# Adding the rows of 23 expert steps in DRAM by indexed transfers, and the last step's rows by 0/1 matrices on TensorE

**Profile.** One profiled execution on the slowest core, in us unless ns is written; L12 is line 12 of the kernel. 1 busy time (PEld: TensorE's weight loads), 2 busy tenths in 40 slices (PEclk: granted clock), 3 DMA queues, 4 the chain that ended last, 5 costly groups with the idle time before them and its releaser, 6 DMA issues. The chain is left out here.

```text
span 1131.5 us, 15113 instructions
## 1 busy us (share of the span) xinstructions
PE 1054.8 (93%) x4912; PEld 484.1 (43%) x4912; DVE 609.3 (54%) x1344; ACT 420.8 (37%) x956; POOL 122.7 (11%) x196
## 2 busy tenths in 40 slices
PE   5899989999999998979999999988999999999945
PEld 2564433344455445644444444444333333333312
DVE  2500799999899999767675343344132232232246
ACT  5421853540595623666776222121111111111113
POOL 0302000000000031330000000011011111111042
PEclk9999999999999997799999999989899999999988
DMA  9703516620500040653000121147579496478248
GB/s 340 245 9 96 224 45 257 223 78 0 112 1 1 1 129 26 186 163 79 1 1 24 50 78 52 68 188 309 216 270 396 176 410 232 176 275 317 88 169 328
DMA packets 72565, 170.83 MB, mean 151 GB/s; under 512 B 26567, under 2 KB 43063, under 8 KB 62121
## 3 DMA queue, kind: packets, MB, share of 16 engines
q1 hardware_dynamic: 57996, 122.79, 30.7%
q0 software_dynamic: 14496, 47.12, 11.5%
HBM read 237.20 MB, written 23.91 MB: 231 GB/s over the span
## 5 line engine op out<-in xcount | busy, mean ns | idle before, releaser
L1509 PE MATMUL psum<-mem 128*64 128x512 f32 x768 | 172.1, 601 | 3.7 <-DMA mem<-in_w_exp_up 2.6
L1009 PE MATMUL psum<-mem 128*128 128x512 f32 (+1 forms) x384 | 147.8, 541 | 1.4 <-DVE mem L2074 0.8
L1029 PE MATMUL psum<-mem 128*128 128x512 f32 x320 | 140.7, 595 | 0.0
L1398 PE MATMUL psum<-mem 128*128 128x512 f32 x256 | 113.1, 595 | 0.7 <-issue 0.7
L1009 PEld LDWEIGHTS psum<-mem 128*128 128x128 f32 x384 | 71.7, 190 | 68.9 <-issue 58.8
L1509 PEld LDWEIGHTS psum<-mem 128*64 128x64 f32 x768 | 53.8, 138 | 103.9 <-issue 100.0
L1029 PEld LDWEIGHTS psum<-mem 128*128 128x128 f32 x320 | 59.9, 190 | 77.6 <-issue 76.3
L1533 PE MATMUL psum<-mem 128*64 128x512 f32 x384 | 87.6, 598 | 2.4 <-DVE mem L2607 2.4
L2615 DVE TENSOR_TENSOR mem<-psum,mem 128x256 f32<-128x256 f32 x24 | 10.2, 424 | 143.2 <-ACT mem L2014 143.2
L2170 DVE TENSOR_SCALAR_CACHE_REDUCE marks<-mem,top_try_low 128x384 uint16<-128x384 uint16 (+2 forms) x96 | 84.5, 942 | 0.6
L2605 DVE SCALAR_TENSOR_TENSOR mem<-psum,mem 128x1024 f32<-128x1024 f32 x24 | 30.8, 1284 | 90.8 <-PE psum L1533 90.8
(11 more groups left out here) (409 smaller groups left out, 1395.3 us busy)
## 6 DMA issues: line engine op xcount, KB each, us to landing
mem<-in_w_exp_gate SPq DMA_DIRECT2D x48, 1024.0 KB
mem<-in_w_exp_up SPq DMA_DIRECT2D x48, 1024.0 KB
mem<-in_w_exp_down SPq DMA_DIRECT2D x48, 1024.0 KB
mem<-in_w_ada SPq DMA_DIRECT2D x24, 1024.0 KB, 15.0
y_of_slot<-mem POOLq DMA_DIRECT2D x24, 512.0 KB, 4.1
mem<-in_x_prompt SPq DMA_DIRECT2D x16, 512.0 KB, 4.6
mem<-in_w_in SPq DMA_DIRECT2D x3, 2048.0 KB, 7.6
h_rows<-mem POOLq DMA_DIRECT2D x8, 512.0 KB, 2.9
```

The lines of the kernel that those rows point to most:

```text
L1009: mm = pe.matmul(bank[0:rows(i), 0:width], h_t[:, k, cols(i)], w[:, k, 0:width], start=(k == 0), stop=(k == KT - 1))
L1029: mm = pe.matmul(bank[:, 0:n_t], w[:, k, c0:c0 + P], h_t[:, k, t0:t0 + n_t], start=(k == 0), stop=(k == KT - 1))
L1398: mm = pe.matmul(psum[0:r, 2 * (p % 2) + c, :], mix_t[:, k, cols(i)], w_out[:, k, c * 512:(c + 1) * 512], start=(k == 0), stop=(k == KT - 1))
L1509: mm = pe.matmul(psum[half_rows(half), 2 + u, :].rearrange("p (n f) -> p n f", n=2), x_slot_t[:, u, k, half_rows(half)], gate_up_w[2 * u + ...
```

**Timings so far.**

| | before |
|---|---|
| median of three runs | 1132.53 us |
| lowest, highest | 1132.12, 1135.09 us |
| span of the profiled execution (no other time of it is recorded) | 1131.5 us |
| TensorE busy | 1054.8 us (93%) |
| VectorE busy | 609.3 us (54%) |
| ScalarE busy | 420.8 us (37%) |
| GpSimd busy | 122.7 us (11%) |
| expert loop, first matmul to the last `down` | 777.8 to 1081.1 us |
| from there to the end | 50.4 us |

**Computes.**

```python
def hmoe(h, ...):
    ...                                    # the group with the largest logit, then its 2 best experts
    weights = pg * we / jnp.sum(we, axis=-1, keepdims=True)
    eid = grp * EXPERTS_PER_GROUP + ei
    gates = jnp.sum(jax.nn.one_hot(eid, N_EXPERTS, dtype=jnp.float32) * weights[..., None], axis=-2)
    out = jnp.zeros_like(h)
    for e in range(N_EXPERTS):
        a = jax.nn.silu(h @ w_eg[e]) * (h @ w_eu[e])
        out = out + gates[..., e:e + 1].astype(h.dtype) * (a @ w_ed[e])
    return out

    x = x + g_a * (mix @ w_out)
    h2 = modulate(rms_norm(x, norm2_g), sh_m, sc_m)
    x = x + g_m * hmoe(h2, ...)
    ...
    y_prompt = rms_norm(xp, final_norm_g)
    y_sample = rms_norm(xs, final_norm_g)
```

**Modification.** The rows of the slots are no longer kept apart in DRAM. `y_dram` has one row for each token; prompt rows start as the residual `x1` (stored tile by tile as it is made), the sample rows as zeros. For steps 0 to 22 GpSimd adds the step's rows to the tokens' rows in DRAM by two indexed transfers with an add, 64 rows each, each waiting until the one before it is complete. Empty slots go to spare rows. Once the 46 adds are complete, nine plain transfers read the rows back. The rows of step 23 stay in `y_rows`; for each tile TensorE multiplies them by a matrix of zeros and ones (`token_hot`), and the sum with the read rows is made on VectorE or, for three tiles, on TensorE. `keep_y` and the hand-over around it work in two pieces of 512 columns. The order of the tiles in the tail begins with tile 0. Token numbers are counted from 1, with 0 for an empty slot, so `h2_rows` has a row of zeros ahead.

```diff
-    h2_dram = nc.dram_tensor("h2_rows", (TOK, D), F32, kind="Internal").ap()
-    y_of_slot = nc.dram_tensor("y_of_slot", (SLOTS, D), F32, kind="Internal").ap()
+    h2_dram = nc.dram_tensor("h2_rows", (1 + TOK, D), F32, kind="Internal").ap()
+    y_dram = nc.dram_tensor("y_rows_of_tokens", (TOK + BLK, D), F32, kind="Internal").ap()
...
-        TAIL_ORDER = (8, 0, 1, 2, 3, 4, 5, 6, 7)
-        TAIL_PE = (1, 3, 5, 6)
+        TAIL_ORDER = (0, NT, *range(1, NT))
+        TAIL_PE = (2, 4, 6)
...
+            def store_x1(p):
+                i = OUT_ORDER[p]
+                sp.wait_ge(s_x1, 2 * (p + 1))
+                if i < NT:
+                    sp.dma_start(y_dram[i * P:(i + 1) * P, :], x1[:, i, :]).then_inc(s_y_init, 16)
...
+            sp.wait_ge(s_down, 2 * (STEPS - 1))
+            sp.wait_ge(s_y_added, 32 * (STEPS - 1))
+            for i in TAIL_ORDER:
+                sp.dma_start(y_a[0:rows(i), i, :], y_dram[i * P:i * P + rows(i), :]).then_inc(s_yp[i], 16)
...
+            pool.wait_ge(s_zero_rows, 16 * (2 + BLK // NS))
+            pool.wait_ge(s_y_init, 16 * NT)
...
-                if j >= GATHERED_BEFORE:
-                    stored = j - GATHERED_BEFORE
-                    pool.wait_ge(s_y_rows, stored + 1)
-                    pool.dma_start(y_of_slot[stored * P:(stored + 1) * P, :], y_rows[:, stored % 2, :]).then_inc(s_ys[stored % 2], 16)
-            pool.wait_ge(s_ys[0], 16 * (STEPS // 2))
-            pool.wait_ge(s_ys[1], 16 * (STEPS // 2))
-            pool.wait_ge(s_routed, SLOTS_KNOWN)
-            for i in TAIL_ORDER:
-                r = rows(i)
-                for n, y in enumerate((y_a, y_b)):
-                    at_pair = slot_i[0:r, n * TILES + i:n * TILES + i + 1]
-                    pool.indirect_dma_start(y[0:r, i, :], None, y_of_slot, bass.IndirectOffsetOnAxis(at_pair, axis=0)).then_inc(s_yp[i], 16)
+                done = j - GATHERED_BEFORE
+                if 0 <= done < STEPS - 1:
+                    pool.wait_ge(s_y_rows, 2 * (done + 1))
+                    if done == 0:
+                        pool.wait_ge(s_routed, ROWS_KNOWN)
+                    for half in range(2):
+                        if done + half >= 1:
+                            pool.wait_ge(s_y_added, 16 * (2 * done + half))
+                        to_rows = bass.IndirectOffsetOnAxis(to_row_i[:, half, done:done + 1], axis=0)
+                        pool.indirect_dma_start(y_dram, to_rows, y_rows[BLK * half:BLK * (half + 1), done % 2, :], None,
+                                                compute_op=ALU.add).then_inc(s_y_added, 16)
...
             of_slots((2, 0), slot_low, slot_token, range(TILES)).then_inc(s_ids_turned, 1)
+            of_slots((4, 0), slot_low, slot_token, range(TILES), ((1, 0),)).then_inc(s_ids_turned, 1)
...
-                if j >= 1:
-                    pe.wait_ge(s_y_rows, j)
                 for c in range(2):
+                    if j >= 1:
+                        pe.wait_ge(s_y_rows, 2 * (j - 1) + c + 1)
                     for m in range(2):
...
-                mm.then_inc(s_down, 1)
+                    mm.then_inc(s_down, 1)
...
+            def last_rows(p, c):
+                i = TAIL_ORDER[p]
+                r, last_u = rows(i), (STEPS - 1) % 2
+                mm = pe.matmul(tail_banks(p)[0:r, c, :], token_hot[:, cols(i)], y_rows[:, last_u, c * 512:(c + 1) * 512],
+                               start=True, stop=(i not in TAIL_PE))
+                if c == 1 and i not in TAIL_PE:
+                    mm.then_inc(s_tail_psum, 1)
+
+            def rows_so_far(p):
+                i = TAIL_ORDER[p]
+                if i in TAIL_PE:
+                    pe.wait_ge(s_yp[i], 16)
+                    for c in range(2):
+                        mm = pe.matmul(tail_banks(p)[:, c, :], ident, y_a[:, i, c * 512:(c + 1) * 512], start=False, stop=True)
+                    mm.then_inc(s_tail_psum, 1)
...
             def keep_y(j):
 
                 u = j % 2
-                dve.wait_ge(s_down, j + 1)
                 if j >= 2:
-                    dve.wait_ge(s_ys[u], 16 * (j // 2))
+                    dve.wait_ge(s_y_added, 32 * (j - 1))
...
+                for c in range(2):
+                    at_c = slice(c * 512, (c + 1) * 512)
+                    dve.wait_ge(s_down, 2 * j + c + 1)
+                    own.wait(own.did(dve.scalar_tensor_tensor(y_rows[:, u, at_c], psum[:, 6 + c, :], weight_of[:, 0, j:j + 1],
+                                                              gate_m[:, 0, at_c], ALU.mult, ALU.mult)))
+                    dve.scalar_tensor_tensor(y_rows[:, u, at_c], psum[:, 6 + c, :], weight_of[:, 1, j:j + 1],
+                                             y_rows[:, u, at_c], ALU.mult, ALU.add).then_inc(s_y_rows, 1)
+
+            def mark_last_rows():
...
+                for i in range(TILES):
+                    own.did(dve.tensor_scalar(token_hot[:, cols(i)], K("place_no")[:, 0:rows(i)], last_cut[:, i:i + 1], None, ALU.is_equal))
...
-            def add_pair(i):
+            def add_rows(p):
+                i = TAIL_ORDER[p]
                 r = rows(i)
-                dve.wait_ge(s_yp[i], 32)
-                y = y_a[0:r, i, :]
+                dve.wait_ge(s_tail_psum, TAIL_ORDER_DONE[p])
+                dve.wait_ge(s_yp[i], 16)
                 if i == NT:
-                    own.wait(own.did(dve.tensor_tensor(y, y, y_b[0:r, i, :], ALU.add)))
+                    y = y_a[0:r, i, :]
+                    own.wait(own.did(dve.tensor_tensor(by_bank(y), tail_banks(p)[0:r], by_bank(y), ALU.add)))
                     own.wait(own.did(dve.tensor_tensor(y, y, gate_m[0:r, 1, :], ALU.mult)))
+                    dve.tensor_tensor(x1[0:r, i, :], x1[0:r, i, :], y, ALU.add).then_inc(s_y_sum, 1)
                 else:
-                    own.wait(own.did(dve.tensor_tensor(x1[0:r, i, :], x1[0:r, i, :], y_b[0:r, i, :], ALU.add)))
-                dve.tensor_tensor(x1[0:r, i, :], x1[0:r, i, :], y, ALU.add).then_inc(s_y_sum, 1)
+                    dve.tensor_tensor(by_bank(x1[:, i, :]), tail_banks(p), by_bank(y_a[:, i, :]), ALU.add).then_inc(s_y_sum, 1)
```

More of the change, by code:

```diff
@@ L46 @@
 FAR = 2 * BLOCKS
-SLOTS = BLOCKS * BLK
 EPS = 1e-6
@@ L78, in constants @@
     block_shift = -BLK * np.array([1 + j // 2 if j % 2 == 0 and half == 1 else STREAM + 1 for half in range(2) for j in range(STEPS)])
+    block_own = BLK * np.array([0 if j % 2 == 0 else STREAM * (1 + half) + j // 2 for half in range(2) for j in range(STEPS)])
     parts = {
@@ L93, in constants @@
         "block_shift": np.broadcast_to(block_shift[None, :], (P, BLOCKS)),
+        "block_own": np.broadcast_to(block_own[None, :], (P, BLOCKS)),
         "block_cols": np.pad(np.stack([block_cap, block_shift], axis=1), ((0, P - BLOCKS), (0, 0))),
-        "token_no": (P * np.arange(TILES)[None, :] + s) * (P * np.arange(TILES)[None, :] + s < TOK),
-        "place_no": np.broadcast_to(np.arange(BLK)[None, :], (P, BLK)),
+        "token_no": (P * np.arange(TILES)[None, :] + s + 1) * (P * np.arange(TILES)[None, :] + s < TOK),
+        "spare_row": TOK + 1 + s % BLK,
+        "place_no": np.broadcast_to(np.arange(P)[None, :], (P, P)),
+        "tile_start": np.broadcast_to(P * np.arange(TILES)[None, :] + 1, (P, TILES)),
+        "last_block": np.where(s < BLK, block_own[STEPS - 1], block_own[BLOCKS - 1]),
         "run_on": np.broadcast_to(np.arange(TILES * EG)[None, :] % EG > 0, (P, TILES * EG)),
@@ L383, in hybrid_decoder_step @@
         ones16 = at16(R0 + 1536, P)
-        row_of_slot = at(R0 + 1618, 2 * TILES)
         pair_low_i = at(R0 + 2086, 2 * TILES).bitcast(I32)
@@ L388, in hybrid_decoder_step @@
         ended = at(R0 + 2070, NE)
+        ids_f = at(R0 + 2110, 2, STEPS)
+        spare_f = at(R0 + 2158, 2, STEPS)
+        is_own = at(R0 + 936, 2, STEPS, r=BLK)
         expert_f = at(R0 + 2240, 2, STEPS)
@@ L392, in hybrid_decoder_step @@
         assert X_SLOT + 2 * D <= G
-        slot_i = sb("slot_i", [P, 2 * TILES], I32)
+        to_row_i = sb("to_row_i", [BLK, 2, STEPS], I32)
         expert_i = sb("expert_i", [1, 2, STEPS], I32)
@@ L416, in hybrid_decoder_step @@
         y_sq = at(G + 3584, D)
+        token_hot = at(G + 5632, TOK)
+        last_id = at(R0 + 936 + BLOCKS, 1)
+        last_own = at(R0 + 937 + BLOCKS, 1)
+        last_cut = at(R0 + 938 + BLOCKS, TILES)
         top_t = sb("top_t", [P, 7], I32)
@@ L435, in hybrid_decoder_step @@
         a_min = sb("a_min", [P, NT, 8])
-        a_sum = sb("a_sum", [P, NT, 8])
         a_inv = at(G + 10368, 2 * NT * GQ)
+        a_sum = at(G + 10880, NT, 8)
         logit_part = at(G + 8192, 2, P)
@@ L504, in hybrid_decoder_step @@
         s_routed = sem("s_routed")
-        PICKED, GROUPS_CENTRED, EXPERTS_ENDED, TOKENS_MARKED, EXPERTS_KNOWN, WEIGHTS_MARKED, SLOTS_KNOWN = 1, 2, 3, 4, 5, 6, 7
+        PICKED, GROUPS_CENTRED, EXPERTS_ENDED, TOKENS_MARKED, EXPERTS_KNOWN, WEIGHTS_MARKED, ROWS_KNOWN = 1, 2, 3, 4, 5, 6, 7
         s_ranks = sem("s_ranks")
```

(146 more changed lines are left out.)

**Forecast.** TensorE was to bound the loop, the 18 indexed reads the end. Step 22's rows at 1077.3, adds to 1086.8, first read at 1091, VectorE to 1116, last store to 1119; predicted 1120 us, between 1111 and 1143.

**After the run.** The edit cost 2.1% of the run time.

| | before | after |
|---|---|---|
| median, us | 1132.32 (4 runs, 1131.49 to 1135.09) | 1155.97 (4 runs, 1154.83 to 1157.81) |
| ratio | | 1.0211, 95% interval 1.0194 to 1.0228 |
| profiled execution: its time, its span | span 1131.5 | 1156.5, 1154.6 |
| rows of step 22 scaled and kept | 1077.3 | 1105.1 |
| read-back of the rows starts | 1088.3 (18 indexed reads) | 1122.7 (9 plain reads) |

The four runs of before are the three ahead of the change and one more. The interval of the ratio lies wholly above 1, so the kernel became slower; it reaches from just under to just over 2%.

What follows compares the result with a forecast made beforehand.

Steps and rivals of the forecast that it cites:

- TensorE's 12.13 us a step: Expert loop: TensorE bounds it, one step following the next at 12.13 us; rows of step 22 finished at 1077.3 us.
- the last pair: After step 22: two indexed adds of 256 KB, one behind the other, 4.7 us each with issue, 9.5 us, to 1086.8.
- The tail: Behind the adds: first read lands at 1091; VectorE's 23 us and 2 us waiting reach 1116; last store ends at 1119.
- The strongest way to the other side: Expert loop: queued adds at 7 us make pairs 14 us against 12.13; TensorE waits, end near 1150 us; slower 0.19.
- What was taken to lie off the path: Stores of initial rows, 18 extra small matmuls, marking last rows, keeping a step's rows in two pieces: off the path.

**Why the prediction was wrong: the price of an add beside weight loads.**

The main cause: the 46 indexed adds wait for one another, at 6.79 us each on average in the expert loop, so a step's pair takes 13.6 us where TensorE needs 12.13, and the loop follows the adds. The kernel took 1155.97 us instead of 1132.32. With the two halves of a step added to two tables, so that two adds may overlap, the same number of added bytes took 1120.45 us (the second table was not read back); with the second halves left out, so one add a step instead of two, it took 1114.38 us.

Point by point:

- The step that failed: the loop was taken to keep TensorE's 12.13 us a step with the adds in it, and an add was priced for the last pair only, at 4.7 us with its issue, from plain stores that landed in 4.1 us. For the last pair the price held: its two adds took 9.7 us, where 9.5 was forecast, with no weight loads beside them. In the loop an add took up to 9.9 us from issue to issue beside weight loads, and 6.79 on average. So the rows of step 22 were kept at 1105.1 us instead of 1077.3, and their adds began another 7.8 us later, because those of step 21 were still under way. The read-back began at 1122.7 us where 1086.8 was forecast: 35.9 us, all of the miss of 36 us.
- The tail was right in size. It was forecast that nine plain reads would replace 18 indexed ones and that 32.2 us would pass from the start of the reads to the end; it was 31.9 (43.2 before). What limits this stretch was only partly right. VectorE was to be busy for 23 us and to wait some 2 us for ScalarE; from its first sum to the end of its last scaling it was busy for 22.0 of 24.8 us, and the chain of waits runs through TensorE's matmuls from 1131 to 1147 us. That the sum came so close is in part luck.
- The strongest way to the other side that was named was the right one, a pair of 14 us and an end near 1150; it was thought unlikely (slower: 0.19). It should have weighed more: in the loop before the change the plain store of 512 KB landed in 4.1 us, but the indexed gather of 512 KB in 7.5, and the gather was the only indexed transfer there to go by. An add moves half of that, 256 KB.
- What was taken to lie off the path did so, as far as the total shows. In the run with two tables the stores of initial rows, the extra matmuls, the marking of the last rows and the keeping in two pieces were all there, and it took 1120.45 us, where 1120 was forecast for the whole change. That it agrees to a microsecond is luck in part: there the last two adds overlapped, which the forecast did not have, and the rows of step 22 were kept some 2 us later than it had.

The failure needs three things together, and each taken away alone brings the time back: the wait of every add for the one before (two tables: 1120.45 us), the adding (plain indexed writes in the same chain land in 4.63 us on average instead of 6.21: 1119.31 us), and the weight loads beside it (every step computing with the weights of the first two, none loaded anew: 1119.83 us). It is not the amount of traffic: from 812 to 1082 us the run with two tables moved 68.67 MB against 65.86 and kept the DMA engines busier (share 0.82 against 0.79), and TensorE waited neither for gathers nor for adds there.

The wait can't just be dropped, since the halves of a step can hold the same token. The Trainium skill, "DMA: Bandwidth & Descriptors", section "Rules for kernel authors", says that an accumulating transfer reads its destination and writes it later with nothing held in between, and asks to wait for the earlier transfer's semaphore; no run here shows an addition that was lost.

**What to carry to other kernels.**

A chain of transfers that wait for one another has a pace of its own: multiply its mean time from issue to issue, beside the other traffic of that stage, by the links in a step, and compare that with the step. A median or a landing time from a quiet stretch won't do (here the median landing was 4.9 us and the mean link 6.79). Where the product comes near the step or above it, break the chain before counting the gain at the end: two destinations or one link a step took the wait out of this loop. Neither run did the whole work, though; what it costs to read back and add a second table was not measured.

**What the runs showed of the hardware.**

- An indexed add of 64 rows of 4 KB keeps GpSimd for 1.42 us, an indexed write of the same rows for 0.90, and the gather of 128 rows for about 1.0.
- From 812 to 1082 us the software queue, which carries the gathers too, moved 22.09 MB with the adds (two tables) and 22.24 MB with the writes, but its packets took 36.5% of the 16 engines' time against 26.1%. The Trainium skill, "Collectives: The Full Stack", section "The bandwidth ceiling: the fold count and why AG ≠ RS ≠ AR", explains the lower pace of a reduce-scatter by its reading two sources for each chunk; the larger share for the same bytes agrees with that in direction. The share is no fixed price of an add: without weight loads the adds and gathers took 42.8% for 21.76 MB.
- An add landed hardly sooner for being in one of two overlapping chains: from 812 to 1082 us in 6.28 us on average, against 6.50 in the single chain. The medians, 5.2 and 5.4 us in the two chains against 6.4 in the single one, suggest a larger gain, because the landing times lie in two groups.
- Without weight loads the 46 adds landed in 4.6 us (median), with a longest wait for an add of 3.7 us; beside them single adds took up to 9.6 us to land.
- Where TensorE waited, its granted clock fell: 0.93 as a mean over 900 to 950 us (1.00 is the full 2.4 GHz), and 1.00 in the same window of all four experiments and of the kernel before. Over the whole loop the matmuls of `down` took 626 ns on average, against 598 before.
